# Decoder layer on eight cores: squares of the norms released by age, a low-priority queue for the last norm, other banks and orders of block products

**Trace summary.** How to read it: one execution, slowest core, us unless ns; L and a number is a source line. 1 busy time by engine, 2 the same in 40 slices (tenths; PEclk the granted TensorE clock), 3 DMA queues, 4 the chain that set the end, 5 groups by cost and what they waited for, 6 DMA issues and landing times.

```text
span 1313.4 us, 18641 instructions; the slowest of 8 cores (1283.9 to 1313.4 us)
## 1 busy us (share of the span) xinstructions
PE 1205.6 (92%) x6162; PEld 550.2 (42%) x6162; DVE 738.9 (56%) x1359; ACT 484.5 (37%) x829; POOL 98.6 (8%) x182
## 2 busy tenths in 40 slices
PE   6599999999999989999997899989999898999895
PEld 3254444544444433444442344434444343444342
DVE  1435555743434577766554787764524467765744
ACT  2423333212344445444413344411344344555112
POOL 1000000001000000001010000100100000000010
PEclk7788888999999999999998899989999898999898
DMA  9434333437710127746354678435931023545444
GB/s 241 75 64 65 65 65 60 69 49 105 131 34 17 18 47 162 146 79 103 59 79 77 124 149 176 77 57 89 142 67 33 17 49 58 88 80 93 73 72 144
DMA packets 36860, 111.65 MB, mean 85 GB/s; under 512 B 3616, under 2 KB 13984, under 8 KB 36000
## 3 DMA queue, kind: packets, MB, share of 16 engines
q0 software_dynamic: 31584, 88.62, 42.1%
q1 hardware_dynamic: 4176, 20.45, 4.5%
q10 hardware_dynamic: 1008, 1.41, 0.4%
HBM read 190.67 MB, written 8.39 MB: 152 GB/s over the span
## 4 chain that ended last, share of the span: by engine, by line
PE 80%; DVE 8%; ACT 5%; issue 4%; DMA 2%; DVEq 0%; ACTq 0%; POOL 0%; POOLq 0%
PE psall L571 37%; PE psall L837 15%; PE psall L951 9%; PE psall L799 4%; PE psall L1223 2%; PE psall L583 2%; DVE hq_sb L482 2%; PE psall L694 2%; PE psall L544 2%; DMA gains_sb<-gains 2%; PE psall L1106 1%; DVE u_sb L514 1%; PE psall L470 1%; PE psall L1107 1%; DVE x_sb L1349 1%
## 5 line engine op out<-in xcount | busy, mean ns | idle before, releaser
L571 PE MATMUL psall<-hq_sb,w_sb 128*128 128x512 bf16 x1344 | 321.3, 392 | 6.7 <-DMA w_sb<-wf 1.9
L571 PE MATMUL psall<-ht_sb,w_sb 128*128 128x512 bf16 x1008 | 250.2, 400 | 23.3 <-DVE w_sb L379 13.5
L571 PEld LDWEIGHTS psall<-hq_sb,w_sb 128*128 128x128 bf16 x1344 | 133.0, 100 | 181.8 <-issue 64.7
L379 DVE TENSOR_TENSOR w_sb<-w_sb 128x512 bf16<-128x512 bf16 (+1 forms) x480 | 185.5, 413 | 22.6 <-DMA w_sb<-wf 1.5
L514 DVE TENSOR_TENSOR u_sb<-psall,u_sb 128x512 f32<-128x512 f32 x168 | 116.1, 691 | 137.0 <-PE psall L571 98.2
L571 PEld LDWEIGHTS psall<-ht_sb,w_sb 128*128 128x128 bf16 x1008 | 99.6, 101 | 158.7 <-issue 77.0
L362 POOL DMA_DIRECT2D w_sb<-wf x148 | 82.8, 560 | 1057.1 <-DVE a_sb L525 222.7
L511 ACT ACTIVATE u_sb<-psall 128x512 f32<-128x512 f32 x168 | 100.3, 597 | 153.2 <-PE psall L571 119.1
L951 PE MATMUL psall<-hq_sb,w_sb 128*128 128x512 bf16 x544 | 127.1, 389 | 7.0 <-DVE mix_sb L1165 5.3
L837 PE MATMUL psall<-a_sb,w_sb 128*128 128x512 bf16 x528 | 129.2, 390 | 2.6 <-ACT psall L511 2.6
L537 ACT ACTIVATE sq_sb<-x_sb 128x512 bf16<-128x512 f32 x80 | 48.7, 627 | 223.8 <-DVE x_sb L705 190.8
(11 more groups left out here) (103 smaller groups left out, 943.9 us busy)
## 6 DMA issues: line engine op xcount, KB each, us to landing
w_sb<-wf POOLq DMA_DIRECT2D x128, 512.0 KB, 8.2
w_sb<-wm POOLq DMA_DIRECT2D x16, 768.0 KB, 15.9
outT<-x_sb SPq DMA_DIRECT2D x16, 512.0 KB, 4.9
w_sb<-wf POOLq DMA_DIRECT2D x20, 384.0 KB, 8.2
x_sb<-xs SPq DMA_DIRECT2D x2, 2048.0 KB, 20.2
x_sb<-xs SPq DMA_DIRECT2D x6, 512.0 KB, 20.6
eb_sb<-biasT SPq DMA_DIRECT2D x2, 1024.0 KB, 20.4
mk_sb<-maskT SPq DMA_DIRECT2D x2, 1024.0 KB, 22.9
```

The source lines that it names most:

```text
L379: S.op("dve", lambda e: e.tensor_tensor(out=w[:, o, 0:c], in0=w[:, i0, 0:c], in1=w[:, i1, 0:c], op=op), reads=[w.k(i0, slice(0, c)), w.k(i ...
L571: inst = e.matmul(ps[b], lhsT=w[:, wi, c * 128:(c + 1) * 128], rhs=h_op(which, c)[0], start=(start and c == 0), stop=(c == 3), skip_group_ ...
```

**Starting point.**

| | before |
|---|---|
| time, median of 3 (lowest to highest) | 1314.48 us (1314.26 to 1336.6) |
| profiled execution: its time, span of its slowest core | 1315.04 us, 1313.4 us |
| spans of the eight cores | 1312 to 1313 us on cores 0 to 3, 1310.5 and 1312.8 on 4 and 5, 1283.9 and 1285.9 on 6 and 7 |
| TensorE (PE), matmuls | busy 1205.6 us, 92% |
| VectorE (DVE) | busy 738.9 us, 56% |
| ScalarE (ACT) | busy 484.5 us, 37% |
| chain that ended last | PE 80%, DVE 8%, ACT 5%, issue 4%, DMA 2% |

**Computes.**

```python
x = x + 0.5 * swiglu(rms_norm(x, g1), w_gate1, w_up1, w_down1)      # D=1024, D_FF=2816
h = rms_norm(x, g_mix)
q, k, v, u, gate_b, gate_c = split(h @ w_in)                         # 512,128,128,512,512,512
attn = sliding_window_sink_attention(q, k, v, sinks, rel_table)      # window 128, 8 heads, 2 kv heads
conv = gate_b * causal_short_conv(gate_c * u, conv_w)                # depthwise, width 3
mixed = concatenate([rms_norm(attn, ga), rms_norm(conv, gc)])
x = x + mixed @ w_out
x = x + 0.5 * swiglu(rms_norm(x, g2), w_gate2, w_up2, w_down2)
x = rms_norm(x, g_final)                                             # swiglu: (silu(h@wg) * (h@wu)) @ wd
```

**Change tried.**

- Squares for a norm go to six scratch rows instead of three. The matmul that sums a square is given to TensorE only once it is one or two product groups old (`now`, `tick`, `flush_pend(age)`), no longer at once. The mixer's output projection uses the same queue in place of its own eight squares and one block of eight matmuls.
- The halo's norm before the mixer (8 squares, 8 matmuls, Ln, Exp) moves from the beginning of the mixer into the last down product.
- The split leads use other pairs of banks, add the first `part1_out` between the lead's products, and give each split pair four banks of its own choice, the two norm banks 6 and 7 among them.
- The final norm's multiplies of the stage before (`low`) are taken two at a time from the fourth pair on, no longer three at a time from the first, and one at a time in the down product; the load of the bias tables moves behind the first plain down product.
- The plain down product of tile 1 is cut into three parts, the first of which goes before the last block product.
- At the start the four plain products of the first two pairs come in another order with the halo's norm after the third, and the 150 matmuls on ones that the kernel began with are no longer issued.
- In the attention loop `att_C` of two blocks ago comes before `att_B` of the last block; `Exp` of the sinks moves ahead of the attention loop.

```diff
@@ -20,6 +20,7 @@
 NPAIR = 11
 NJ = (4, 4, 3)
 EPS = 1e-6
+NSQ = 6
 G_FFN1, G_MIX, G_FFN2, G_FINAL, G_CONVN, G_CONVW = 0, 8, 16, 24, 32, 36
 NGCOL = 48
 MIXW = [[("k", 0), ("v", 0), ("q", 0)], [("q", 1), ("q", 2), ("q", 3)]] + \
@@ -254,7 +255,7 @@
 
         def mk_h_down(e):
             ns["T"] = M.take(e, "T_sb", [128, 3, 11, 512], BF16)
-            ns["sq"] = [M.take(e, "sq%d_sb" % i, [128, 512], BF16) for i in range(3)]
+            ns["sq"] = [M.take(e, "sq%d_sb" % i, [128, 512], BF16) for i in range(NSQ)]
 
         def mk_h_mix(e):
             M.take(e, "skiph_sb", [128, 4096], F32)
@@ -527,20 +528,24 @@
 
 
         jobs, pend = [], []
+        now = [0]
+
+        def tick():
+            now[0] += 1
 
         def sq_step(n):
             for _ in range(n):
-                if jobs:
+                if jobs and len(pend) < NSQ:
                     job = jobs.pop(0)
-                    q = sqb[st_["sq"] % 3]
+                    q = sqb[st_["sq"] % NSQ]
                     st_["sq"] += 1
                     S.op("act", lambda e, job=job, q=q: e.activation(out=q[:], in_=x_ap(job[0], job[1], job[2]), func=AF.Square),
                          reads=[x_k(job[0], job[1], job[2])], writes=[q.k()])
-                    pend.append((job, q))
-
-        def flush_pend():
-            while pend:
-                (x, kc, t, b, start, stop, done), q = pend.pop(0)
+                    pend.append((job, q, now[0]))
+
+        def flush_pend(age=0):
+            while pend and now[0] - pend[0][2] >= min(age, pend[0][0][7]):
+                (x, kc, t, b, start, stop, done, _), q, _ = pend.pop(0)
                 S.op("pe", lambda e, b=b, q=q, start=start, stop=stop: e.matmul(ps[b], lhsT=ones[:], rhs=q[:], start=start, stop=stop),
                      reads=[q.k(), ones.k()], writes=[PB(b)])
                 if done is not None:
@@ -548,11 +553,19 @@
 
         def all_jobs():
             while jobs or pend:
+                sq_step(NSQ)
                 flush_pend()
-                sq_step(3)
-            flush_pend()
...
-        def ffn(st, tag, x, lead, lead_mid, between, has_halo, pre_jobs, after_mm, done0, done1):
+
+        def halo_sq():
+            for kc in range(8):
+                sq_row(None, kc, "h")
+
+        def halo_stat():
+            rh = norm_stats("h", 5)
+            for kc in range(8):
+                later(("h", "h"), lambda kc=kc: h_mul(None, kc, "h", G_MIX, rh))
+
+        def ffn(st, tag, x, lead, lead_mid, between, has_halo, pre_jobs, after_mm, done0, done1, low_hook):
             def gprod(n, b, P, start):
                 w = W[n % NSLOT]
                 wi, which = PROD[P]
@@ -585,7 +598,7 @@
                         return inst
                     S.op("pe", mm, reads=[w.k(wi), hq.k(2 * half + t)], writes=[PB(b)])
 
-            LB = [(2, 5), (1, 4), (0, 3)]
+            LB = [(0, 3), (1, 4), (2, 5)]
 
...
@@ -604,17 +617,16 @@
                 amul(j, 0, ps[bu], PB(bu), s)
 
             def pair(j, ng, nu, split):
-                if split and j > 0:
-                    put(ps[1], PB(1), p1b[2 * j][:], p1b[2 * j].k())
-                    put(ps[4], PB(4), p1b[2 * j + 1][:], p1b[2 * j + 1].k())
-                elif split:
-                    need(("t", 1))
-                    part1_out(0)
-                    part1_out(1)
-                    put(ps[1], PB(1), p1b[0][:], p1b[0].k())
-                    put(ps[4], PB(4), p1b[1][:], p1b[1].k())
-                    need(("t", 2))
-                    part1_out(2)
+                a0, b0, c0, a1, b1, c1 = 0, 1, 2, 3, 4, 5
+                if split:
+                    b0, b1, c0, c1 = [(0, 3, 6, 7), (1, 4, 2, 5), (0, 3, 6, 7)][j]
+                    if j == 0:
+                        need(("t", 2))
+                        part1_out(1)
+                    if j == 1:
+                        part1_out(2)
+                    put(ps[b0], PB(b0), p1b[2 * j][:], p1b[2 * j].k())
+                    put(ps[b1], PB(b1), p1b[2 * j + 1][:], p1b[2 * j + 1].k())
                 else:
                     gprod(ng, 0, 1, True)
...
@@ -626,46 +638,47 @@
                     w_s3(ng)
                     w_s3(nu)
                 drain(2)
-                gprod(ng, 2, 5, True)
+                gprod(ng, c0, 5, True)
                 if split:
-                    gprod(nu, 5, 5, True)
-                gprod(ng, 1, 6, False)
...
                 amul(j, 1, u2b[1][:], u2b[1].k(), u2b[0])
-                drain_low(3)
+                if j > 2:
+                    drain_low(2)
                 fin_pair(j)
 
...
@@ -731,13 +744,16 @@
             base = st_["consumed"]
             kind, nlead = lead
             if kind == "plain":
+                pass
+                plain_t(0, *get(0), 0)
+                pass
+                lead_mid(0)
+                pass
+                plain_t(0, *get(0), 1)
+                plain_t(1, *get(1), 0)
+                lead_mid(1)
+                plain_t(1, *get(1), 1)
                 for j in range(nlead):
-                    plain_t(j, *get(j), 0)
-                    if j == 0:
-                        lead_mid(0)
-                    plain_t(j, *get(j), 1)
-                    if j == 0:
-                        lead_mid(1)
                     halo_gu(j, *get(j))
                     fin_pair(j)
                 bg.extend(h_sums()[3:4])
@@ -747,6 +763,9 @@
                     part1(j, *get(j))
                     if j == 0:
                         lead_mid()
+                    if j == 1:
+                        need(("t", 1))
+                        part1_out(0)
                 for j in range(1, nlead):
...
@@ -786,29 +805,25 @@
                 for lo, hi in ((0, 4), (4, 8), (8, 11)):
                     later(("T", P), lambda lo=lo, hi=hi: t_sum(o, a_, b_, lo, hi))
 
-            def plain_down(k, t, banks):
-                ns_ = dget(k)
-                for jg in range(3):
...
-                    if not (has_halo and k == 0):
-                        release(1)
-                    if k == 4:
-                        flush_pend()
+            def plain_jg(k, t, jg):
+                n = dget(k)[jg]
...
+                        row(o, t)
+                tick()
 
             def dprod(dp, P, start):
                 b = 3 * (dp % 2) + {1: 0, 2: 0, 6: 1, 7: 1, 4: 1, 5: 2, 3: 2}[P]
@@ -819,7 +834,7 @@
                 for jg in range(3):
                     n = ns_[jg]
                     if jg == 2:
-                        flush_pend()
+                        flush_pend(1 if (dp, P) == (2, 4) else 2)
                     if wi >= 4:
                         need(("w", n))
                     if wi == 2:
@@ -838,8 +853,11 @@
                                             start=(start and jg == 0 and c == 0), stop=(jg == 2 and c == NJ[jg] - 1), skip_group_check=not start)
                         return inst
                     S.op("pe", mm, reads=[w.k(wi, slice(0, NJ[jg] * 128))] + [rk(j) for j in js(jg)], writes=[PB(b)])
-                sq_step(2)
+                tick()
+                sq_step(3)
                 drain(2)
+                if dp > 0:
+                    drain_low(1)
 
             def down_halo(k, dp, b):
                 ns_ = dget(k)
@@ -866,10 +884,14 @@
             t_sums(5)
             t_sums(6)
             dsums(0)
-            plain_down(0, 0, {3: 3, 7: 4})
+            for jg in range(3):
+                plain_jg(0, 0, jg)
+                if not has_halo:
+                    release(1)
             if has_halo:
                 down_halo(0, 3, 5)
                 release(3)
+            low_hook()
             t_sums(7)
             t_sums(4)
 
@@ -884,11 +906,15 @@
                     down_halo(1 + dp, dp, 2 if dp == 1 else 5)
                     for n in dget(1 + dp):
                         w_s3(n)
+                    if dp == 2:
+                        halo_sq()
                 dprod(dp, 2, False)
                 xadd(b0, dp, 1)
                 row(dp, 1)
...
                 dprod(dp, 6, False)
                 xadd(b0 + 1, dp, 0)
                 if dp < 2:
@@ -903,14 +929,20 @@
                 row(4 + dp, 0)
                 if dp < 2:
                     first_prod(dp + 1)
+                else:
+                    plain_jg(4, 1, 0)
                 dprod(dp, 4, False)
                 xadd(b0 + 1, 4 + dp, 1)
                 row(4 + dp, 1)
                 release(3)
-            plain_down(4, 1, {3: 3, 7: 4})
-
-
-        def mixer(st, x, norm_t1):
+            release(1)
+            for jg in range(1, 3):
+                plain_jg(4, 1, jg)
+                release(1)
+                flush_pend(2)
+
+
+        def mixer(st, x, norm_t1, done0, done1):
             mix, conv = MX[st]["mix"], MX[st]["conv"]
             eb, mk = MX[st]["eb"], MX[st]["mk"]
             pool_bank = dict(S=0, M=0, N=0, c6=0)
...
@@ -1083,6 +1113,8 @@
                     return inst
```

(155 more changed lines are left out.)

8 lines of the change are left out of this document (3 added, 5 removed).

**Outcome.** Faster: a run takes 4.2% less time than it did.

| | before | after |
|---|---|---|
| median | 1314.87 us (lowest 1314.26) | 1260.56 us (lowest 1258.39) |
| ratio | | 0.9576, 95% interval 0.9542 to 0.961: faster |
| span of the slowest core in the trace | 1313.4 us | 1260.5 us |
| mean granted clock, by core | 0.940 to 0.966 | 0.978 to 0.984 |

Whatever the kernel, some executions have cores of one die at a lower clock for a long part of the span (up to 1477 us in all): the two medians count one each (1336.6 and 1371.06 us), the ratio leaves them out.

The account below looks back on a forecast made before the run. TensorE, busy for 92% of the span, was taken as the bound. Waits saved (28 us) plus clock (about 3) less new waits (4) gave about 27 us: 1287 us, range 1266 to 1303.

Parts of the forecast that it names:

- the 0.81: Granted clock between 90 and 160 us, TensorE nearly always busy; largest uncertainty, some 30 us more would go if lifted everywhere.
- 3 of clock, around the leads of stage 1: In the 51 us around stage 1's leads, clock granted at 0.87; fewer gaps should return about 3 us.
- Waits for weight sums: Mostly where stage 1 begins: 13.5 us, of which a later low-priority queue and other banks should save 9.
- Waits for squares: Squares summed as soon as issued cost 12.9 us in 13 waits; releasing them by age saves about 9.
- Waits for the halo's norm: Two halo waits, 4.7 and 3.9 us, mostly covered by products put in between: 6 us saved.
- Waits for the activation sums before the second feed-forward block: Cost 7.0 us before the second block, of which 2 go with the earlier first norm.
- New waits: 4 us set against the gain: slots released later at the start, more VectorE work in last pairs, squares queuing on ScalarE.
- The opening matmuls: 150 matmuls at the start, run before the first operands exist; removing them otherwise leaves TensorE's work as it is.
- The other side: Fewer gaps make the reduced clock last another 150 us, costing nearly 28 us, ending at 1320 us; slower given 0.04.

**Why the prediction was wrong.**

The kernel went from 1314.87 to 1260.56 us, 54.3 us less; forecast were 1287 us, 27 less, with 1266 as the low end. The direction was right; the total was off by one term, which the sum did not hold.

**The main cause, which the sum left out.** About half of the gain is TensorE's clock in the first 230 us. In the kernel before it was granted at 0.81 from 75 to 235 us on six of eight cores, and a whole pair of products took 16.8 us; in the changed kernel it is 1.00 and 13.9 us. The forecast saw the 0.81, priced its absence at some 30 us and then called it an uncertainty, with no part of the change as its cause, so that its sum held nothing for it. That is the step that failed. The cause is the order of the first four plain products: put alone into the kernel before it gave 1286.9 us against 1314.6, and taken out of the changed kernel alone it gave 1280.5 us against 1257.8. The order itself is worth nothing beside that: in either kernel the cores with the old order and no reduced clock ended where the cores with the new order do (1283.9 and 1285.9 us against 1281.8 to 1284.0, 1252.0 and 1244.3 against 1247.5 to 1255.2). The old order had an idle gap of 5 us at 60 us, while the halo's norm went through ScalarE and VectorE, with the clock down to its lower level and back in front of a long dense run; the new order puts 32 matmuls there. With only that gap filled by idle matmuls the clock stayed at 1.00 in the one undisturbed run on such a chip (1288.3 us), which points at the gap and does not prove it. The new order has an idle gap of 4.5 us of its own, at 83 us in that run, with the clock down and back in front of 120 us of dense work, and there 0.81 never comes; what makes the gap at 60 us different stays open. On another chip the kernel before took 1287.4 us without the reduced clock, so there this part of the gain would not have been there.

**The rest of the sum was right in total, by luck.** From 1286.9 us, the kernel before with the new order alone, to 1260.6 us are 26.3 us, where the forecast had 27 for everything but the clock of the beginning: 24 of waits and 3 of clock, around the leads of stage 1. The split came out otherwise. Behind the first 240 us the traces differ by 27.0 us, of which only 10.7 are idle time of TensorE and 16.3 are busy time on the same matmuls, nearly all where the granted clock rose. The waits were taken about twice too high and the clock some five times too low. By terms, as waits of TensorE:

- Waits for weight sums, forecast 9 us less. Where stage 1 begins they fell from 11.2 to 3.0 us, in the whole trace only from 13.5 to 10.1, since the new order of the first products brings a wait of 4.5 us at 84 us (with that order alone they were 17.6). Starting the final norm's multiplies later was worth some 7 us: with them at once the kernel took 1265.6 us, against 1256.7 to 1260.1.
- Waits for squares, forecast 9 us less: 12.9 became 7.9. With every square summed at once the changed kernel took 1338 us, since its output projection then waits 1.8 us for each of 32 rows (57.9 us). The forecast did not see that the age is a condition for that part of the change, and only priced it for the down products, where the waits went from 12.9 to 3.6.
- Waits for the halo's norm, forecast 6 us less: 8.6 became 3.1.
- Waits for the activation sums before the second feed-forward block, forecast 2 us less: 7.0 became 4.3.
- New waits, forecast 4 us: the products that wait for ScalarE's copies between banks went from 2.6 to 9.1 us.

**The opening matmuls.** That they lie ahead of any real operand and cost nothing to drop was right: without them the kernel before took 1313.4 us against 1314.6, and with them the changed one 1259.1, against 1257.8 to 1260.6 without. From 15 to 25 us the clock of core 0 was at 0.50 again, before the first products came.

**The other side.** That fewer gaps might make the reduced clock last longer was given as the way to a slower kernel; in the comparisons another order with the gap at 60 us closed made it vanish, on every core.

**What to carry to other kernels.**

A granted clock that differs between cores doing the same work is a price to be put into the sum, not a remark on its uncertainty: look at what TensorE did just before it changed, and ask whether the change touches that place. Where such a fall follows an idle gap, try products that are ready in that gap, and judge it on more than one chip, since the same program lost 27 us on two chips and nothing on a third; that closing the gap is what helped is likely here and not shown. A gap costs more than its own length: behind the first 240 us, 10.7 us less idleness came with 16.3 us less busy time. When a sum over partitions follows a product through two other engines, give it to TensorE a group later: at once, it cost 1.8 us a row here.

**What the runs showed of the hardware.**

- The level of 0.81 came and went in pairs of cores: in one run of the kernel before cores 0, 1, 6 and 7 ended at 1310 to 1313 us and the others at 1284 to 1288, in the changed kernel with the old order cores 2 and 3 alone stayed free. The Trainium skill (TensorE: Matmul & The Clock Gate, Part 1) tells of a peak-current limit of 13/16 of the clock for a whole die once three of its cores run dense matmuls. The size agrees, 0.8125 against 0.81. The rest does not: cores of one die differed, and later all cores were granted 0.97 to 1.00 over 100 us of unbroken matmuls, in the same execution.
- It ended by itself, in the midst of dense work: in the kernel before it began at 73 to 75 us and ended at 234 to 236 us on each of the six cores, 161 us later, and it ended at the same time in the changed kernel with the old order.
- The clock may fall to its lower level and return without this: on cores 6 and 7 before, and in the gap at 83 us of the kernel before with the new order, on all eight cores.
- A wait shorter than 3 us was followed by a low clock too: behind one of 2.9 us for a weight sum (kernel before, 726 to 729 us) the clock was 0.67 and twelve matmuls took 4.1 us; behind one of 0.3 us (changed kernel, 693 us) it was 1.00, and they took 2.75.
- Before the clock's first change in a trace its record can read 1.00 while matmuls take the time of the lower level: in the changed kernel eight of 512 columns took 3.57 us at the start, and 1.9 us where the clock was 1.00 later.
- The same program took 1314.6, 1287.4 and 1314.2 us on three chips.
